# A transformer step on one core: order of VectorE's work and distance of the transposes in attention

## The diff under test

A constant TURN = 3 replaces the distance 2 of the transposes; products follow one step behind them. Everything counted from that distance moves by one step. On VectorE the order within a step becomes: maximum of n, reciprocal of n-1, due steps of the selection, pt_l of n-3.

```diff
+TURN = 3
...
-        return range(len(self.items) + 6)
+        return range(len(self.items) + TURN + 4)
...
-        return self.index[("su", NS - 1, 1)] + 6
+        return self.index[("su", NS - 1, 1)] + TURN + 4
...
-                n = max(self.index[self.last_unit[key]] + 3, self.index[("pct", key[1])] + 1)
+                n = max(self.index[self.last_unit[key]] + TURN + 1, self.index[("pct", key[1])] + 1)
...
-        self.sample_out = {self.index[("su", s, 1)] + 4: s for s in range(NS)}
+        self.sample_out = {self.index[("su", s, 1)] + TURN + 2: s for s in range(NS)}
...
             scores(n, plan.items[n])
-        if plan.unit_at(n - 2):
-            transposes(plan.unit_at(n - 2))
-        if plan.unit_at(n - 3):
-            products(plan.unit_at(n - 3))
+        if plan.unit_at(n - TURN):
+            transposes(plan.unit_at(n - TURN))
+        if plan.unit_at(n - TURN - 1):
+            products(plan.unit_at(n - TURN - 1))
...
-        if plan.unit_at(n - 2):
-            pt_high(act, copy, st, plan, plan.unit_at(n - 2))
+        if plan.unit_at(n - TURN):
+            pt_high(act, copy, st, plan, plan.unit_at(n - TURN))
...
     for n in plan.steps():
-        for step, arg in due.get(n, []):
-            step(arg)
-        if plan.unit_at(n - 1):
-            coefficients(plan.unit_at(n - 1))
         it = plan.items[n] if n < len(plan.items) else (None, None)
         if it[0] == "cmp":
             with_mask(n, it[1])
         elif it[0] in ("u", "su"):
             maximum(n, it)
-        if plan.unit_at(n - 2):
-            pt_low(dve, st, plan, plan.unit_at(n - 2))
+        if plan.unit_at(n - 1):
+            coefficients(plan.unit_at(n - 1))
+        for step, arg in due.get(n, []):
+            step(arg)
+        if plan.unit_at(n - TURN):
+            pt_low(dve, st, plan, plan.unit_at(n - TURN))
```

## The computation

```python
def chunk(args):                       # 128 query rows; 16 heads, 4 kv groups, head size 64
    ...
    p_c = masked_softmax(s_c, m_c)     # compressed branch: 32 pooled keys
    ...                                # its probabilities choose 8 blocks of 64 keys
    s_s = jnp.einsum('bqgrd,bgqkd->bqgrk', qc, kg) * scale
    p_s = masked_softmax(s_s, m_s[:, :, :, None, :])       # selected branch
    o_s = jnp.einsum('bqgrk,bgqkd->bqgrd', p_s.astype(vg.dtype), vg)
    ...
    p_w = masked_softmax(s_w, m_w)                         # window branch, 512 keys back
    o_w = jnp.einsum('bqgrk,bkgd->bqgrd', p_w.astype(wr.dtype), wr[:, :, 1])
    return gc[..., 0:1] * o_c + gc[..., 1:2] * o_s + gc[..., 2:3] * o_w
```

## Baseline

| | |
|---|---|
| median of 3 runs | 3090.0 us |
| the profiled execution's own time | 3079.0 us |
| its span | 3077.2 us |
| TensorE matmul busy | 2900.0 us, 94% |
| VectorE busy | 1886.0 us, 61% |
| ScalarE busy | 1113.7 us, 36% |
| GpSimd busy | 495.6 us, 16% |
| mean granted TensorE clock | 0.972 |

### Its profile

The page is one execution under the profiler, slowest core; times in us unless marked ns, Lnnn a source line. Parts: engine busy times, 40 slices in busy tenths (PEclk is TensorE's granted clock), DMA queues, the critical chain, the costliest instruction groups (busy, mean ns, idle before and its releaser), DMA issues.

```text
span 3077.2 us, 52132 instructions
## 1 busy us (share of the span) xinstructions
PE 2900.0 (94%) x19771; PEld 2762.6 (90%) x19771; DVE 1886.0 (61%) x3302; ACT 1113.7 (36%) x2297; POOL 495.6 (16%) x444
## 2 busy tenths in 40 slices
PE   7999999999999999998888888888899999999999
PEld 6999999999999998998777777775798999999999
DVE  6323357766677753458557777774626777666773
ACT  3000123333333322333356655563603333333331
POOL 4112340000000022000244333332233000000000
PEclk9999999999999999999789999997999999999999
DMA  3111111111111113310100000002031111111112
GB/s 120 49 41 44 42 39 49 49 34 48 48 48 48 48 42 102 126 57 31 54 1 1 1 1 1 1 22 84 22 113 35 49 49 48 34 48 48 48 48 80
DMA packets 52738, 142.26 MB, mean 46 GB/s; under 512 B 8618, under 2 KB 23850, under 8 KB 51242
## 3 DMA queue, kind: packets, MB, share of 16 engines
q1 hardware_dynamic: 52586, 140.22, 13.4%
HBM read 125.53 MB, written 18.73 MB: 47 GB/s over the span
## 4 chain that ended last, share of the span: by engine, by line
PE 72%; DVE 15%; ACT 5%; issue 5%; POOL 1%; DMA 1%; DVEq 0%; SPq 0%; ACTq 0%; POOLq 0%
PE acc L121 40%; PE acc L454 7%; PE acc L896 7%; DVE x L700 3%; PE acc L1520 3%; PE aux L1579 3%; PE aux L454 3%; PE acc L473 2%; ACT p L1705 2%; DVE nmax L1986 2%; DVE pt_l L1647 1%; DVE clo L684 1%; POOL p L1776 1%; PE aux L1594 1%; PE acc L1485 1%
## 5 line engine op out<-in xcount | busy, mean ns | idle before, releaser
L121 PE MATMUL acc<-mhi,whi 128*128 128x364 f32 x1536 | 343.7, 332 | 10.5 <-DVE mlo L187 10.5
L121 PE MATMUL acc<-mhi,wlo 128*128 128x364 f32 x1536 | 340.5, 330 | 0.0
L121 PE MATMUL acc<-mlo,whi 128*128 128x364 f32 x1536 | 340.3, 330 | 0.0
L121 PEld LDWEIGHTS acc<-mhi,whi 128*128 128x128 f32 x1536 | 268.7, 190 | 12.6 <-issue 10.5
L103 ACT ACTIVATE whi<-raw 128x1024 fp32r<-128x1024 f32 x112 | 117.9, 1053 | 428.0 <-PE acc L121 400.5
L121 PEld LDWEIGHTS acc<-mlo,whi 128*128 128x128 f32 x1536 | 268.8, 189 | 0.0
L121 PEld LDWEIGHTS acc<-mhi,wlo 128*128 128x128 f32 x1536 | 268.3, 189 | 0.0
L1776 POOL TENSOR_SCALAR p<-p,coef,gates 128x640 f32<-128x640 f32 (+7 forms) x256 | 198.5, 782 | 365.7 <-DVE coef L1942 365.1
L454 PE MATMUL acc<-bh,chi 128*128 128x272 f32 x1176 | 246.7, 291 | 9.5 <-DVE x L700 9.5
L454 PE MATMUL acc<-bh,clo 128*128 128x272 f32 x1176 | 243.0, 288 | 0.0
L454 PE MATMUL acc<-bl,chi 128*128 128x272 f32 x1176 | 242.9, 288 | 0.0
(11 more groups left out here) (261 smaller groups left out, 6522.4 us busy)
## 6 DMA issues: line engine op xcount, KB each, us to landing
raw<-in_w_units_dram SPq DMA_DIRECT2D x168, 512.0 KB, 3.2
rraw<-in_w_rows_dram SPq DMA_DIRECT2D x9, 1024.0 KB, 5.0
x<-in_xT_dram SPq DMA_DIRECT2D x8, 546.0 KB, 8.0
x_spill<-x SPq DMA_DIRECT2D x1, 4368.0 KB, 16.5
x<-x_spill SPq DMA_DIRECT2D x8, 546.0 KB, 4.3
out_yT_dram<-x SPq DMA_DIRECT2D x8, 546.0 KB
cc<-in_cmp_pool_dram SPq DMA_DIRECT2D x16, 256.0 KB, 2.8
out_s_win_dram<-in_cache_win_dram SPq DMA_DIRECT2D x1, 3968.0 KB
```

The source lines that it names most:

```text
L121: ins = pe.matmul(st.acc[:, 3 * m_set + n, 0:PIECE], w[:, slot, c:c + P], h[:, k, n * PIECE:(n + 1) * PIECE], start=(k == 0 and n_pass == ...
```

## Measured

About level: a run takes 0.24% more time than it did.

The changed kernel takes 3092.34 us (median of 20 runs, 3081.05 to 3101.30); the kernel before, run beside it, takes 3083.97 us (20 runs). The ratio is 1.0024, with a 95% interval of 1.0014 to 1.0034: it is slower by about 8 us, or a quarter of a per cent. The profiled execution took 3101.3 us (span 3099.5). It was the slowest of the 20, 9 us above their median, while that of before was 5 us under its own. The two traces therefore lie some 14 us further apart than the medians.

The account below looks back on a forecast made before the run. TensorE sets attention's pace, with about 80 us of gaps. Removing 22 us of p, 22 of pt_l and 7 of other waits gives 51, less about 6 given back: 3090 - 45 = 3045 us, range 3022 to 3078.

Parts of the forecast that it names:

- Where TensorE's gaps lie: In attention, about 80 of 585 us are TensorE gaps: 43.9 waiting for pt_l, 22.1 for scaled p, 14 smaller waits.
- I take off all 22 us of p.: In attention, three steps of distance remove the transposes' whole wait for GpSimd's scaled p, 22 us.
- The loop through p: In attention, exponential through copy to pt_h takes an estimated 4.5 us against a 5.15 us pace; three steps give about 7.7.
- Half of the 44 us of pt_l.: In attention, the transposes' wait for VectorE's pt_l of an earlier piece falls by half, 22 us.
- The maximum put first as a use of idle time: On VectorE in attention, the maximum first uses time spent waiting for the previous exponential; no separate size given.
- The extra step gives back about 6.: In attention, the extra step of fill and drain, with small new gaps of later products, costs about 6 us.
- The way to the other side: On VectorE, the reciprocal holds pt_l behind it; pt_l wait grows 22 us, extra step adds 6: 3096 us; slower 0.08.

## Afterwards

### Why the prediction missed

The prediction was 3045 us with a range of 3022 to 3078, and 86% for faster; the kernel came out at 3092.34 us and slower, ratio 1.0024 (1.0014 to 1.0034).

**Main cause of the outcome.** The forecast gain did not come because the greater distance took away only TensorE's wait for p, and other waits took its place. In tiles 0 to 3 TensorE stood idle for 24.2 us in place of 30.6, in tiles 4 to 7 for 57.7 in place of 51.1: together 81.9 in place of 81.7. What tips the sum to slower is SyncE's queue in the stage of the samples, where the 64 sample rows pass through attention. The products of a sample release its value slot one step later, the values wait for that, and the keys of the next sample stand behind them. TensorE waits up to 5.5 us for keys and then works at 1.2 GHz. With the keys put ahead of the values and nothing else changed, the stage goes from 71.4 to 56.4 us in the traces and the kernel from 3092.34 to 3084.74 us, a ratio of 1.0000 (0.9990 to 1.0010) to the kernel before in place of 1.0024.

**Where TensorE's gaps lie.** That about 80 us of 585 are gaps was right, and so were the names of the waits. They were taken as one sum over the whole of attention, and that is where the steps below go wrong. (Of the 43.9 us of waits for pt_l 41.3 lie within these 585 us, so the smaller waits beside them were about 16.5 us and not 14. This changes little.)

**"I take off all 22 us of p."** The prediction took the whole wait of the transposes for GpSimd's scaled p as gained. Of that wait, 18.9 us were in tiles 0 to 3 and only 3.0 in tiles 4 to 7. In the early tiles it did go, to 0.5 us, but 12 us came back there: the wait for pt_l rose from 6.7 to 12.0 and that of the scores for the exponential from 0.3 to 6.6. These tiles were 10.2 us shorter, of which 6.4 us are less idle time and the rest is mostly work that moved to the next stage. A wait that is removed uncovers the one just behind it, and this was not priced.

**The loop through p as "nearly as long as the pace".** The prediction added up the way of a unit from its exponential to the copy of its transposes as 4.5 us, against 5.15 us from one pair of units to the next, and concluded that p was the late one. In tiles 0 to 3 p was indeed late. In tiles 4 to 7, from which those durations were taken, it was not what held the transposes. Matched unit by unit, p lay ready 1.15 us before its transposes in the median. The greater distance made this 3.1 us and bought nothing.

**"Half of the 44 us of pt_l."** The prediction took off half of the wait of the transposes for VectorE's pt_l, 22 us. This is the step that failed most. Over attention that wait was 43.9 us before and 46.5 after. The transposes write into two PSUM banks, and a bank comes free when VectorE has finished pt_l of the piece two before. Two pieces make a unit there, so it is always a matter of the previous unit, at any distance. Steps of distance add no bank and no time on VectorE. The test was to shorten pt_l itself: with it computed for only one block of a piece in tiles 4 to 7, the kernel before took 3055.37 us, 26 us less, and those tiles 346.1 in place of 362.2 us. Even so the changed kernel with the same cut needed 346.7 us there. So VectorE's work on pt_l holds these tiles; whether by the banks or by the length of its queue is not shown, as the cut shortens both.

**The maximum put first as a use of idle time.** Alone, at the old distance, it costs 20 us (3101.45 us, ratio 1.0057, 1.0037 to 1.0077), since the reciprocal and p then come later and TensorE's wait for p goes from 22.1 to 68.4 us. The distance of three hides this: the greater distance with VectorE's old order takes 3089.14 us, ratio 1.0024, the same ratio as with the new order. VectorE did wait less for the previous exponential (61.7 us before, 20.3 after), but its maximum then waited longer for the scores (its two largest such waits were 28.3 and 19.4 us before, 70.7 and 30.3 after).

**"The extra step gives back about 6."** This was the prediction's price for one more step of fill and drain. By the traces the last two stages took 12.8 us more, 9.0 in the samples and 3.8 at the end of attention, where from the last exponential to the last product now 9.4 us pass in place of 7.2. With the keys of the samples loaded ahead of the values the changed kernel got back 7.6 us. The prediction counted fill and drain and did not ask which loads wait for the products that moved.

**The way to the other side.** The prediction's slower case was a growing wait for pt_l behind a reciprocal, 3096 us. Its number is near the measured time and its mechanism is not the one found: that wait grew by 2.6 us, and with the greater distance alone, where the reciprocal stands where it always did, the kernel is as slow. That the number was near is luck.

**The clock.** For 117 runs of these kernels the mean granted clock is known. Straight lines with a common slope, one for the runs of each kernel, give about 2.0 us for each 0.001 of mean clock. The medians are 0.967 for the changed kernel and 0.9705 for 44 runs of the kernel before, so by that slope some 7 of the 8 us go with the clock. The traces show the same: over the four stages of attention TensorE is busy 12.0 us longer for the same work and idle 5.3 us longer. In the samples the clock is a consequence of the waits: with the keys first it rose by itself, from 0.64 to 0.79. A mean lower by 0.001 is 6.2 us more at half speed in this span, so one such microsecond costs an estimated 0.33 us. The Trainium skill, in "TensorE: Matmul & The Clock Gate", section "Terms", puts the penalty at the throttled time times one minus the granted share, which is 0.5 at half rate. Here the measured cost is lower, and the measurement decides.

**What stays open.** Why tiles 4 to 7 take 14.7 us more with the whole change is only argued. TensorE is idle 6.6 us more there (51.1 to 57.7), above all in more waits of the scores for the exponential (8.4 to 11.7 us) and of the transposes for pt_l and p (37.5 to 40.5). It is busy 8.1 us more (311.13 to 319.25), of which an estimated 3 to 4 us are the 25 matmuls that moved there from the stage before, and the rest goes with the granted clock, which falls from 0.98 to 0.95. The single waits grew longer (3.7 against 1.5 us at most), which would fit the clock, but no run took these longer waits away by themselves. With the distance alone these tiles lost 7.4 us, at a clock of 0.97. Putting pt_l ahead of the reciprocal on VectorE, or a third PSUM bank for the transposes, was not tried. That the keys put first gave the kernel before nothing (3085.03 us, ratio 1.0013) is explained only by argument: the values, loaded later, may then be the late ones.

### What to carry to other kernels

Split a wait by stage before it is added up: the 22 us of p sat almost wholly in one third of attention, and the durations that "explained" them came from another. A greater distance between producer and consumer pays only where the late datum is on the path; where a buffer is handed back late, what helped was a shorter hold of it (26 us here), and one more buffer may, which was not tried. Before moving the work that releases a slot, list all who wait for that slot, the DMA queue among them, and what else stands behind them in the same queue.

### What the runs showed of the hardware

Waits of TensorE cost more than themselves. Behind one of 5.5 us the eight score matmuls of a sample went from 0.66 to 1.10 us and a sample step from 2.60 to 4.78 us. With the keys loaded ahead of the values the stage was 15.0 us shorter in the trace, while TensorE's idle time in it fell by only 4.0 us (7.1 to 3.0). The other 11.0 us were busy time (64.3 to 53.4 us for 350 and 344 matmuls), with the granted clock at 0.79 in place of 0.64. This compares single traces, and that of the changed kernel was its slowest execution. By the medians the whole gain was 7.6 us.

Single traces of equal work do not always agree. Between the changed kernel and that with its keys first, which differ only later, two stages of 215 and 377 us repeated to 0.1 us. Between the kernel before and the same kernel with its keys first, tiles 0 to 3 took 224.9 and 227.9 us, at granted clocks of 0.89 and 0.87, while TensorE's idle time was 30.6 and 30.2 us. So 3 us in a stage can be the clock alone, and idle time is the steadier measure.
